# Weights of a hybrid decoder layer handed over as slabs, contiguous per partition

## The edit

Each weight is laid out in HBM slab by slab, `[slab][partition]`, so that what one partition takes in one transfer is contiguous. The transfers, their destinations, sizes, semaphores, waits and order are the same. The new layout is made by make_in_maps, ahead of the launch. The destination of a slab is contiguous in each partition too, but for w_out, whose two slabs interleave in runs of 512 columns.

```diff
--- before.py
+++ after.py
@@ -464,22 +464,24 @@
 
     x_d = din("x", [SEQ, D])
     ccol_d = din("ccol", [128, 8])
-    wada_d = din("w_ada", [D, 6 * D]).rearrange("(kc p) n -> p kc n", p=128)
+    wada_d = din("w_ada", [4, 128, 2, 2048])
+    wada2_d = din("w_ada2", [8, 128, 8, 512])
     badac_d = din("b_ada_col", [128, 6, 8])
     bada_d = din("b_ada", [6 * D])
     wprec_d = din("w_pre_col", [128, 8])
     wpreffnc_d = din("w_preffn_col", [128, 8])
     wpost_d = din("w_post", [D])
     wpostffn_d = din("w_postffn", [D])
-    win_d = din("w_in", [D, DIN]).rearrange("(kc p) n -> p kc n", p=128)
+    win_d = din("w_in", [7, 128, 8, 512])
+    wgate_d = din("w_in_gate", [128, 8, 8])
     cw_d = din("dn_conv_col", [128, 12, 4])
     alog_d = din("dn_a_log", [NH])
     dtb_d = din("dn_dt_bias", [NH])
     nw_d = din("dn_norm_w", [DH]).rearrange("(p o) -> p o", o=1)
     scw_d = din("sc_conv_col", [128, 4, 3])
-    wout_d = din("w_out", [D, D]).rearrange("(kc p) n -> p kc n", p=128)
-    wff1_d = din("w_ff1", [D, DFF]).rearrange("(kc p) n -> p kc n", p=128)
-    wff2_d = din("w_ff2", [DFF, D]).rearrange("(fc p) n -> p fc n", p=128)
+    wout_d = din("w_out", [2, 128, 8, 512])
+    wff1_d = din("w_ff1", [8, 128, 8, 512])
+    wff2_d = din("w_ff2", [8, 128, 4, 1024])
     identb_d = din("ident_bf", [128, 128], BF16)
     tri_d = din("tri", [128, 128])
     masks_d = din("masks", [128, 8, 128], BF16)
@@ -1558,12 +1560,12 @@
             pool_at = Once(pool)
 
             for j in range(4):
-                pool.dma_start(out=wst[j], in_=wada_d[:, 2 * j:2 * j + 2, 0:2048]).then_inc(wst_in[j], 16)
-            pool.dma_start(out=wgate_s, in_=win_d[:, :, GATE_C0:GATE_C0 + 8]).then_inc(gate_in, 16)
+                pool.dma_start(out=wst[j], in_=wada_d[j]).then_inc(wst_in[j], 16)
+            pool.dma_start(out=wgate_s, in_=wgate_d).then_inc(gate_in, 16)
             for i in (0, 1, 2, WIN_Z, WIN_C, WIN_H, WIN_B):
-                pool.dma_start(out=win_s[i], in_=win_d[:, :, WIN_C0[i]:WIN_C0[i] + 512]).then_inc(win_in[i], 16)
+                pool.dma_start(out=win_s[i], in_=win_d[i]).then_inc(win_in[i], 16)
             for j in (4, 5):
-                pool.dma_start(out=wst2[j % 2], in_=wada_d[:, :, j * 512:(j + 1) * 512]).then_inc(wst2_in[j % 2], 16)
+                pool.dma_start(out=wst2[j % 2], in_=wada2_d[j - 4]).then_inc(wst2_in[j % 2], 16)
             pool.memset(nhalf, -0.5).then_inc(coef_pool, 1)
             pool.memset(sgn8[:, 0:4], 1.0).then_inc(coef_pool, 1)
             pool.memset(sgn8[:, 4:8], -1.0).then_inc(coef_pool, 1)
@@ -1592,10 +1594,10 @@
                     root(bc[:, 3:4], bc[:, 2:3], 1.0 / D, EPS, lb_pool, 4 * t + 2)
 
             def load_ff1(i):
-                pool.dma_start(out=ff1_s[i], in_=wff1_d[:, :, i * 512:(i + 1) * 512]).then_inc(ff1_in[i], 16)
+                pool.dma_start(out=ff1_s[i], in_=wff1_d[i]).then_inc(ff1_in[i], 16)
 
             def load_ff2(i):
-                pool.dma_start(out=ff2_s[:, i * 4:(i + 1) * 4, :], in_=wff2_d[:, i * 4:(i + 1) * 4, :]).then_inc(ff2_in[i], 16)
+                pool.dma_start(out=ff2_s[:, i * 4:(i + 1) * 4, :], in_=wff2_d[i]).then_inc(ff2_in[i], 16)
 
             for kind, idx, part, step in PLAN.listed["pool"]:
                 if kind == "ln":
@@ -1669,12 +1671,12 @@
                 elif kind == "ada":
                     if idx < 10:
                         pool_at.wait_ge(ring_pe, ring_done("ada", idx, 0))
-                        pool.dma_start(out=wst2[idx % 2], in_=wada_d[:, :, (idx + 2) * 512:(idx + 3) * 512]).then_inc(wst2_in[idx % 2], 16)
+                        pool.dma_start(out=wst2[idx % 2], in_=wada2_d[idx - 2]).then_inc(wst2_in[idx % 2], 16)
                     elif idx == 11:
                         pool_at.wait_ge(ada_dve, ada_after[11])
                         pool_at.wait_ge(ln_row, 12)
                         for i in range(2):
-                            pool.dma_start(out=wout_s[:, :, i * 512:(i + 1) * 512], in_=wout_d[:, :, i * 512:(i + 1) * 512]).then_inc(wout_in[i], 16)
+                            pool.dma_start(out=wout_s[:, :, i * 512:(i + 1) * 512], in_=wout_d[i]).then_inc(wout_in[i], 16)
                 elif kind == "lnb":
                     lnb(idx, step)
                 elif kind == "dn":
@@ -1820,17 +1822,25 @@
                  dn_norm_w, sc_conv_w, w_out, pre_ffn_norm_w, post_ffn_norm_w, w_ff1, w_ff2):
     f = lambda a: np.ascontiguousarray(np.asarray(a, dtype=np.float32))
     x, c = f(x), f(c)
+
+    def slabs(w, starts, width):
+        rows = np.asarray(w).reshape(-1, 128, w.shape[-1])
+        return f(np.stack([rows[:, :, s:s + width].transpose(1, 0, 2) for s in starts]))
+
+    halves = [s * 512 for s in range(12)]
+    wa, w2 = np.asarray(w_ada[0]), np.asarray(w_ff2[0])
     shared = dict(
-        w_ada=f(w_ada[0]), b_ada=f(b_ada[0]),
+        w_ada=f(wa[:, :2048].reshape(4, 2, 128, 2048).transpose(0, 2, 1, 3)), w_ada2=slabs(wa, halves[4:12], 512), b_ada=f(b_ada[0]),
         b_ada_col=f(np.asarray(b_ada[0]).reshape(6, 8, 128).transpose(2, 0, 1)),
         w_pre_col=f(np.asarray(pre_mix_norm_w[0]).reshape(8, 128).T),
         w_preffn_col=f(np.asarray(pre_ffn_norm_w[0]).reshape(8, 128).T),
         w_post=f(post_mix_norm_w[0]), w_postffn=f(post_ffn_norm_w[0]),
-        w_in=f(w_in[0]),
+        w_in=slabs(w_in[0], WIN_C0, 512), w_in_gate=slabs(w_in[0], [GATE_C0], 8)[0],
         dn_conv_col=f(np.asarray(dn_conv_w[0]).T.reshape(12, 128, 4).transpose(1, 0, 2)),
         dn_a_log=f(dn_a_log[0]), dn_dt_bias=f(dn_dt_bias[0]), dn_norm_w=f(dn_norm_w[0]),
         sc_conv_col=f(np.asarray(sc_conv_w[0]).T.reshape(4, 128, 3).transpose(1, 0, 2)),
-        w_out=f(w_out[0]), w_ff1=f(w_ff1[0]), w_ff2=f(w_ff2[0]),
+        w_out=slabs(w_out[0], halves[:2], 512), w_ff1=slabs(w_ff1[0], halves[:8], 512),
+        w_ff2=f(w2.reshape(8, 4, 128, D).transpose(0, 2, 1, 3)),
     )
     shared.update(_consts())
     maps = []
```

## What the kernel has to compute

```python
mod = silu(c) @ w_ada + b_ada            # shift, scale, gate: mixer and MLP
h = rmsnorm(x, pre_mix) * (1 + sc_m) + sh_m
proj = h @ w_in                          # q k v | z | a b | B C h
# q,k,v: causal conv 4 + silu, l2norm(q,k); gated delta rule, chunked; rmsnorm * silu(z)
# B * causal_conv3(C * h)
x = x + g_m * rmsnorm(concat(A, B) @ w_out, post_mix)
h = rmsnorm(x, pre_ffn) * (1 + sc_f) + sh_f
x = x + g_f * rmsnorm(square(relu(h @ w_ff1)) @ w_ff2, post_ffn)
```

## Baseline

| | before |
|---|---|
| median of 3 runs | 949.2 us |
| profiled execution, its own time | 949.75 us |
| span of its slowest core | 948.2 us |
| spans of the 8 cores | 941.5 to 948.2 us |
| PE, DVE, ACT, POOL busy | 89%, 59%, 49%, 21% |
| software queue | 32352 packets, 38.82 MB, 27.9% of 16 engines |
| hardware queue | 24720 packets, 31.37 MB, 10.9% of 16 engines |

### One profiled run, no edit

One profiled execution on the slowest core, in us unless ns is written; L12 is line 12 of the kernel. 1 busy time (PEld: TensorE's weight loads), 2 busy tenths in 40 slices (PEclk: granted clock), 3 DMA queues, 4 the chain that ended last, 5 costly groups with the idle time before them and its releaser, 6 DMA issues.

```text
span 948.2 us, 20484 instructions; the slowest of 8 cores (941.5 to 948.2 us)
## 1 busy us (share of the span) xinstructions
PE 848.3 (89%) x6864; PEld 534.5 (56%) x6864; DVE 563.8 (59%) x1058; ACT 460.1 (49%) x1088; POOL 203.0 (21%) x465
## 2 busy tenths in 40 slices
PE   0368867998999988999999999999999999999996
PEld 0234534565565644655456666666766766666763
DVE  1159958899999899888533353443535334354412
ACT  1459865877688877667532223222322322232311
POOL 6034432444233334233200010000100000010000
PEclk9998987999999999999999999999999999999999
DMA  8999956152016332039698021020212002021101
GB/s 173 154 204 186 167 85 118 42 98 46 4 29 105 81 56 34 13 53 159 104 176 142 16 89 24 30 72 13 89 24 80 22 27 86 12 89 23 46 1 45
DMA packets 57174, 71.50 MB, mean 75 GB/s; under 512 B 18800, under 2 KB 44528, under 8 KB 57072
## 3 DMA queue, kind: packets, MB, share of 16 engines
q0 software_dynamic: 32352, 38.82, 27.9%
q1 hardware_dynamic: 24720, 31.37, 10.9%
HBM read 96.93 MB, written 8.39 MB: 111 GB/s over the span
## 4 chain that ended last, share of the span: by engine, by line
PE 70%; DMA 9%; DVE 8%; issue 7%; ACT 4%; POOL 1%; DVEq 0%; ACTq 0%; POOLq 0%; SPq 0%
PE pb L1084 24%; PE pb L1113 18%; PE pb L912 15%; PE pb L924 5%; DMA arena<-w_in 5%; DMA arena<-arena 2%; DVE arena L1374 2%; DMA arena<-w_post 1%; DVE arena L1401 1%; PE pb L1025 1%; ACT arena L1133 1%; PE pb L1015 1%; PE pb L968 1%; DVE arena L1486 1%; PE pb L1006 1%
## 5 line engine op out<-in xcount | busy, mean ns | idle before, releaser
L912 PE MATMUL pb<-arena 128*128 128x512 bf16 x896 | 228.8, 390 | 11.2 <-DMA arena<-w_in 4.6
L1084 PE MATMUL pb<-arena 128*128 128x256 bf16 x2048 | 228.8, 273 | 5.8 <-DVE arena L1374 4.0
L1113 PE MATMUL pb<-arena 128*128 128x512 bf16 x1008 | 222.6, 379 | 0.0
L1084 PEld LDWEIGHTS pb<-arena 128*128 128x128 bf16 x2048 | 199.4, 98 | 38.1 <-issue 9.7
L1531 DVE TENSOR_TENSOR arena<-arena 128x512 bf16<-128x512 f32 x128 | 87.4, 691 | 153.5 <-ACT arena L1283 153.5
L1283 ACT ACTIVATE arena<-pb 128x512 f32<-128x512 f32 x128 | 76.3, 596 | 193.6 <-PE pb L1084 174.9
L1113 PEld LDWEIGHTS pb<-arena 128*128 128x128 bf16 x1008 | 98.6, 98 | 112.3
L912 PEld LDWEIGHTS pb<-arena 128*128 128x128 bf16 x896 | 80.2, 100 | 86.9 <-issue 23.7
L1401 DVE SCALAR_TENSOR_TENSOR arena<-arena 128x512 f32<-128x512 f32 x144 | 104.9, 751 | 15.7 <-ACT arena L1177 13.2
L1581 POOL TENSOR_SCALAR arena<-arena 128x1 f32<-128x1 f32 x64 | 14.0, 219 | 458.3 <-DVE arena L1539 229.2
L924 PE MATMUL pb<-arena 128*128 128x512 bf16 x256 | 59.1, 379 | 1.4 <-DVE arena L1427 1.4
(11 more groups left out here) (175 smaller groups left out, 1149.5 us busy)
## 6 DMA issues: line engine op xcount, KB each, us to landing
arena<-x SPq DMA_DIRECT2D x32, 512.0 KB, 4.9
arena<-w_ff POOLq DMA_DIRECT2D x16, 1024.0 KB, 17.2
arena<-w_ada POOLq DMA_DIRECT2D x12, 1024.0 KB, 18.0
out<-arena SPq DMA_DIRECT2D x15, 512.0 KB, 2.7
arena<-w_in POOLq DMA_DIRECT2D x7, 1024.0 KB, 76.5
arena<-w_out POOLq DMA_DIRECT2D x2, 1024.0 KB, 13.2
arena<-b_ada SPq DMA_DIRECT2D x4, 256.0 KB, 8.4
arena<-w_post SPq DMA_DIRECT2D x2, 256.0 KB, 13.9
```

The source lines that it names most:

```text
L912: i = pe.matmul(ps, lhsT=lhsT, rhs=rhs, start=(kc == 0), stop=(kc == 7))
L1084: i = pe.matmul(pbanks[n % 2][:, j * 256:(j + 1) * 256], lhsT=w[:, kc, c0:c0 + 128], rhs=yT[:, kc, g * 256:(g + 1) * 256], start=(kc == 0) ...
L1113: i = pe.matmul(pbanks[2 + 2 * t + nh], lhsT=hidT[b % 2][:, f, t * 128:(t + 1) * 128], rhs=ff2_s[:, fc, nh * 512:(nh + 1) * 512], start=(f ...
```

## Forecast, written ahead of the run

The front was taken as bound by DMA until about 52 us, then by the compute chain. 949 plus 16 for the late w_in start plus 20 at x tile 4 made 985 us, range 956 to 1000.

## On the chip

New time over old: 1.0431, so slower.

The changed kernel takes 989.46 us (median of 5 runs, 989.15 to 990.46) against 949.2 us: 1.0431 times as long, interval 1.0417 to 1.0445. It is 40 us slower. Medians leave out the executions in which the cores of a die show a lower granted clock and take longer; each ratio is against executions of the kernel before that were taken alongside, whose median is 949.3 us in the first four experiments and 949.9 us in the last.

A forecast was written before the change was run, and what follows sets the result against it.

The forecast's parts named there:

- a possible gain: Gate slab before w_in: 1024 tiny rows become 128, counted only in the case that ended at 945 us.
- the two queues take turns row by row: On each of the 16 engines: each row of a small constant waits for one weight row, 353 ns a row before.
- dn_conv_col was forecast near 60 us: Fifth constant, 72nd row of its ring, behind 64 large rows: 50 us plus about 10, instead of 39.6.
- The turn: Time of one 16 KB row on an engine, estimated at 782 ns; an 8 KB row took 391 ns.
- the 10 us that were allowed for x and the start: Front of the kernel: about 10 us added to the 50 us that dn_conv_col waits behind large rows.
- The modulation and gates: DVE work after dn_conv_col, before TensorE starts w_in: 7.4 us more, as before the change.
- the forecast 67.5: TensorE's start of w_in: at about 67.5 us instead of 51.7, 16 late.
- x tile 4 was forecast near 98 us: After the masks, behind 104 large rows: lands near 98 us; ScalarE took it at 62.6 before.
- The second wait: ScalarE at x tile 4: about 20 us more than the 78.5 us in step with the late w_in start.
- nothing later gives time back: Rest of the kernel after x tile 4: no later work gives back the 16 and 20 us.
- the loads of the second half are hidden: Second half: weight loads are hidden behind a busy TensorE.
- The way to the other side: Engines cut 16 KB rows or share by bytes; w_in up to 4.6 us earlier, 945 us; faster by over 0.2%: 0.13.

The follow-up runs named there:

- the first four experiments: Changed kernel with short rows by padding, 949.22 us; 8 KB rows, 958.73 us; 16 KB rows with eight slabs held back, 956.07 us; six held back, 964.78 us.
- the last: Changed kernel with GpSimd's first 13 slabs and the gate columns in their old layout again: 951.15 us, ratio 1.0010.

## Afterwards

### Why the prediction was right, and where its terms were off

- The cause. The change costs 40 us (949.2 to 989.5) because the weight rows that each DMA engine serves in turn with the rows of the other queue are 16 KB instead of 2 and 8 KB, and the small constants and x tiles 4 to 7 are queued beside them: each small row waits for one of them, 0.815 us a turn, and the fifth constant stands behind 64, x tile 4 behind 104. With rows of 8 KB in place of 16, and all else as in the changed kernel but padding, it took 958.7 us; with 16 KB rows and eight slabs issued only after the constants and x tiles 4 and 5, 956.1 us. With the slabs in place but all rows, the gate columns' too, cut to the old lengths by padding, it took 949.2 us: where the slabs lie costs nothing, and the bytes are the same in every run.
- What the gate columns do was overlooked. The forecast counted their 1024 rows becoming 128 only as a possible gain. But 64 tiny rows on each engine, served from 37 to 43 us before the change, were 64 turns at which the constants hardly waited, and 8 are left. An estimate: had they stayed, the 32 turns between the first constant (in at 39.4 us in the changed kernel) and dn_conv_col would have met gate rows, of which 62 on each engine took 6 us before, 0.1 us each; dn_conv_col would be in near 43 us instead of 65.4, 16 KB rows and all, sooner than the 46.5 us at which it was used in the kernel that took 956.1. No run has 16 KB rows with the old gate columns, so how much of the 40 us needs both changes together is not shown.
- That the two queues take turns row by row had been read from landing times alone. It held in the packets: from 40 to 75 us, 795 of the one queue and 795 of the other, with 5.82 and 0.11 MB, and of the small ones 780 have a packet of the other queue beginning at their end. The Trainium skill, "DMA: Bandwidth & Descriptors", section "Queues, rings and completion order", says that an engine goes round between the queues at packet granularity and drains a packet of about 9 to 17 descriptors before it switches. The turning is what the trace shows; that it switches after each single row is what it shows too, and the measurement decides.
- dn_conv_col was forecast near 60 us and was used at 65.5 (39.7 before). Two terms were too small. The turn was put at 782 ns, twice 391 for an 8 KB row, from 748 packets before the change; 2.93 MB are only 716 rows of 4 KB as bf16, the rest are packets of 4 bytes, which makes 409 ns a row and 818 for two. Measured were 0.815 us a turn between the first and the fifth constant, and 0.83 when 16 more rows per engine delayed dn_conv_col by 13.2 us. Over 64 rows that is about 2 us. The other 3 us lie in the 10 us that were allowed for x and the start, for the first constant was in at 39.4 us, where 32 turns of 782 ns and 10 us give 35. The modulation and gates then took 6.4 us, not 7.4, as VectorE no longer had to wait for TensorE there. So TensorE started w_in at 71.9 instead of the forecast 67.5: 20.3 us late, not 16.
- x tile 4 was forecast near 98 us and ScalarE took it at 102.3. 104 large rows at 782 ns and 10 us make 91 us; at 0.815 us and with the 3 us more for x and the start they make 98, and the masks were in at 98.8. The second wait added 19.4 us (39.7 at that point less 20.3), forecast 20. With six slabs held back, this wait is gone and w_in starts at 66.1 us, 5.8 sooner than in the changed kernel: it took 964.8 us, 24.7 less, which is about 5.8 and 19.
- That nothing later gives time back was right: the last block of w_ff2 begins on TensorE at 976.8 us against 936.1, 40.7 later. A small wait was missed: VectorE waits for w_post beside two w_ada slabs, 13.3 us instead of 11.2. With 8 KB rows the same wait was 14.5 us, and it is about half of why that kernel took 958.7 us where 952 was expected.
- That the loads of the second half are hidden held within the noise: with only the slabs after the first 13 in the new layout the kernel took 951.2 us, ratio 1.0010 (0.9995 to 1.0024), though VectorE's wait for w_post was 15.9 us in its trace.
- The way to the other side priced w_in up to 4.6 us earlier. The slab did land earlier in the changed kernel: w_in[0] landed 41.7 us after its issue at 4.4, so at 46.1 us, against 51.5; TensorE could not use it, as dn_conv_col came only at 65.4. With 8 KB rows TensorE did start w_in at 46.9 us instead of 51.7; but x tile 4 came at 67.3 instead of 62.6 and took it back. Rows of 16 KB are not cut into pieces that the other queue can slip between: from 40 to 75 us 710 packets of the software queue wrote 8 KB as bf16 each, a whole row.

### What to carry to other kernels

Before a load is made of longer rows, look at what is queued beside it on the other DMA queue and count rows, not bytes: a small transfer with 8 rows on an engine waits for 8 rows of the large one, here 6.5 us with rows of 16 KB. Make rows long where nothing small is in flight, and where something is, hold the large ones back until it has landed, which gave back 33 of the 40 us here, or issue the small ones first, which no run here tried. Count the rows of the small weight transfers too: merging tiny rows takes turns away from the other queue. And where an engine works in order, a late constant at its front holds all behind it: VectorE stood 57 us for 24 KB.

### What the runs showed that was not expected

- Longer rows do move the same bytes in less engine time. The packets of the software queue took 27.9% of 16 engines over 948.2 us, 264.5 us of all 16, and after the change 23.6% of 988.9, 233.4 us, for the same 38.82 MB: 12% less. The gain is over 2 KB rows: before the change, from 40 to 75 us, a 2 KB row took 125 ns, so eight took 1.0 us, against 0.76 us for a 16 KB row in the same stretch after it. Over 8 KB rows there is none: from 5 to 30 us these took 0.41 us each, and 16 KB rows 0.82. From 40 to 75 us the software queue wrote 5.82 MB after the change, beside almost nothing else, which is 333 GB/s read as float32. The Trainium skill, "DMA: Bandwidth & Descriptors", section "Where 436 GB/s comes from", puts the HBM side at about 358 GB/s for a core; the trace is just under it.
- GpSimd issues faster with fewer rows: the seven w_in slabs took 6.16 us to issue before and 3.77 us after.
